# Three input tensors stored piece by piece for their DMAs, in a one-layer decoder kernel on eight cores

## The chip, the cores and the metric

The kernel runs on all 8 cores of one Trainium2 chip, each core computing 64 of the 512 tokens. There are no collectives. The metric is the time on the device, in microseconds, of the slowest of the eight cores. Every core has its own copy of every input in memory (the reference's arrays are laid out on the host before the launch, by copies and transposes alone).

## The reference, cut to what matters

```
h  = [16 meta tokens ; x]                      # 528 rows of 1024, float32
hn = rms_norm(h)
p  = hn @ W_in            # columns: c_q 256 | c_kv 128 | k_rope 32 | B 512 | C 512 | u 512
attn = multi-head latent attention (8 heads, from c_q, c_kv, k_rope), causal
conv = B * causal_depthwise_conv3(C * u)
h = h + concat(rms_norm(attn), rms_norm(conv)) @ W_out
# PEER: q = rms_norm(h) @ w_query; two halves scored against 128 keys each; per head the 16 best of 128*128 experts
h = h + sum_k gate_k * gelu(u[expert_k] . x) * v[expert_k]     # u, v: 16384 rows of 1024
y = rms_norm(h)[16:]
```

## The kernel before

Each core keeps the whole sequence of 528 positions for the keys and its own 64 tokens (with a halo of 2) for the rest. The model dimension of 1024 is cut into KD = 8 blocks of 128, which lie on the partitions.

What the first part does, in order. For each k of the 8 blocks, ScalarE squares x[k], VectorE multiplies it by the norm's gain, and TensorE multiplies it with the first weights (w_first: the 416 columns c_q, c_kv, k_rope). Then come the norms' statistics, the query and key paths of the attention, and, filled in between them in a fixed order, the convolution's matmuls (conv_cu for C and u, conv_b for B), which read w_conv. Then the output projection (w_out), the queries (w_query) and the scores against the keys.

What the second part does. VectorE chooses the 16 best experts for each of 4 pairs of heads. GpSimd gathers one expert for each of 128 (head, token) rows at a time: 8 KB a row (u and v next to each other), 1 MB a gather, 60 such gathers and 8 half ones for the last four. They land in a ring of 14 slots. VectorE forms the dot products of 8 gathers, ScalarE the gelu and the diagonal weights, TensorE adds the weighted v rows, and that frees the slots for the next gathers.

What orders the transfers. SyncE issues all plain loads on one queue, in the order of the code and mostly without waiting: small tables, then x[k] and w_first[k] in turn for 8 blocks (lines 298 and 299), more tables, then the convolution's weights in 12 pieces of 512 KB (load_conv, line 306) with w_uq, w_uk and limit between them, w_uv and w_out. Then two waits, w_out for the attention, small things and wq[0]; then a wait for the gate matmuls, since wq[1] to wq[3] lie where the convolution's weights were (line 333). GpSimd's gathers go on a queue of their own; both use the same 16 DMA engines of the core. The first gather waits for the first chosen expert, and from the 15th on each waits until its slot's row was added.

Of the kernel before, what the change touches and what calls it, by code (L numbers as in the profile page):

```python
# [21 lines left out]
L = T + META  # L22
# [4 lines left out]
KD = D // 128  # L27
# [3 lines left out]
DC = 512  # L31
# [15 lines left out]
FIRST = QL + KVL + ROPE  # L47
CONV_PARTS = 4
# [44 lines left out]
def build_program(nc):  # L93
# [3 lines left out]
    def dram(name, shape):  # L97
        return nc.dram_tensor(name, shape, f32, kind="ExternalInput").ap()

    small_d, limit_d = dram("small", (128, NSMALL)), dram("limit", (128, 2, KTILES))  # L100
    x_d = dram("x_cols", (128, KD, L))
    own_d, gain_d = dram("own_split", (128, HALF_D)), dram("final_gain", (2, HALF_D + 128))
    wfirst_d = dram("w_first", (128, KD, FIRST))
    ropek_d, ropeq_d = dram("rope_k", (128, KTILES, 2, ROPE)), dram("rope_q", (TOK, 2, ROPE))
    wuq_d, wuk_d, wuv_d = dram("w_uq", (128, 2, HEADS * (NOPE + ROPE))), dram("w_uk", (128, 4, KVL)), dram("w_uv", (128, HEADS * VDIM))
    wconv_d = dram("w_conv", (3, 128, KD, DC))
    wout_d = dram("w_out", (2, 128, 4, D))
    wq_d, keys_d = dram("w_query", (PAIRS, 128, KD, DC)), dram("keys", (128, 2, NK))
    experts_d = dram("experts", (NK * NK, 2 * D))
# [3 lines left out]
    with ctx:  # L113

        def sb(stack, name, shape, dt=f32):
            return stack.enter_context(nc.sbuf_tensor(name, shape, dt))
# [46 lines left out]
        w_conv = [sb(conv_weights, f"w_conv{n}", [128, KD, DC]) for n in range(3)]  # L163
# [6 lines left out]
        w_first = sb(first, "w_first_t", [128, KD, FIRST])  # L170
# [7 lines left out]
        x = sb(front, "x", [128, KD, XPAD])  # L178
# [59 lines left out]
        def sem(name):  # L238
            return ctx.enter_context(nc.semaphore(name))
# [4 lines left out]
        x_loaded, wfirst_loaded = [sem(f"x_loaded{k}") for k in range(KD)], [sem(f"wfirst_loaded{k}") for k in range(KD)]  # L244
        rope_loaded, wuq_loaded, wuk_limit_loaded, wuv_loaded = (
            sem("rope_loaded"), sem("wuq_loaded"), sem("wuk_limit_loaded"), sem("wuv_loaded"))
        wconv_loaded = [[sem(f"wconv_loaded{n}_{h}") for h in range(CONV_PARTS)] for n in range(3)]
# [46 lines left out]
        @block.sync  # L294
        def _(sp):
            sp.dma_start(small[:, 0:NGAINS], small_d[:, 0:NGAINS]).then_inc(gains_loaded, 16)
            for k in range(KD):
                sp.dma_start(x[:, k, 0:L], x_d[:, k, :]).then_inc(x_loaded[k], 16)  # L298
                sp.dma_start(w_first[:, k, :], wfirst_d[:, k, :]).then_inc(wfirst_loaded[k], 16)  # L299
            sp.dma_start(small[:, NGAINS:], small_d[:, NGAINS:]).then_inc(small_loaded, 16)  # L300
            sp.dma_start(rope_k[:, :, :, :], ropek_d).then_inc(rope_loaded, 16)  # L301
            sp.dma_start(rope_q[TOK:, :, :], ropeq_d).then_inc(rope_loaded, 16)

            def load_conv(n, h):
                ks = slice(KD // CONV_PARTS * h, KD // CONV_PARTS * (h + 1))
                sp.dma_start(w_conv[n][:, ks, :], wconv_d[n][:, ks, :]).then_inc(wconv_loaded[n][h], 16)  # L306

            load_conv(0, 0)
            load_conv(1, 0)
            sp.dma_start(w_uq[:, :, :], wuq_d).then_inc(wuq_loaded, 16)  # L310
            load_conv(0, 1)
            load_conv(1, 1)
            sp.dma_start(w_uk[:, :, :], wuk_d).then_inc(wuk_limit_loaded, 16)
            sp.dma_start(limit[:, :, :], limit_d).then_inc(wuk_limit_loaded, 16)
            for h in range(2, CONV_PARTS):
                load_conv(0, h)
                load_conv(1, h)
            for h in range(CONV_PARTS):
                load_conv(2, h)
            sp.dma_start(w_uv[:, :], wuv_d).then_inc(wuv_loaded, 16)  # L320
            sp.dma_start(w_out[1][:, :, :], wout_d[1]).then_inc(wout_loaded[1], 16)

            sp.wait_ge(kv_done, 1)
            sp.wait_ge(q_done, 1)
            sp.dma_start(w_out[0][:, :, :], wout_d[0]).then_inc(wout_loaded[0], 16)
            sp.dma_start(own[:, :], own_d).then_inc(own_loaded, 16)
            sp.dma_start(keys[:, :, :], keys_d).then_inc(keys_gain_loaded, 16)
            sp.dma_start(gain_halves[:, :], gain_d).then_inc(keys_gain_loaded, 16)
            sp.dma_start(wq[0][:, :, :], wq_d[0]).then_inc(wq_loaded[0], 16)

            sp.wait_ge(gates_done, 2)
            for n in range(1, PAIRS):
                sp.dma_start(wq[n][:, :, :], wq_d[n]).then_inc(wq_loaded[n], 16)
            sp.wait_ge(y_ready, 2)
            sp.dma_start(y_d, y_sb[:, :]).then_inc(y_stored, 16)
            sp.wait_ge(y_stored, 16)
# [803 lines left out]
def _rope_table(position):  # L1140

    inv = (1.0 / (np.float32(10000.0) ** (np.arange(0, ROPE, 2, dtype=np.float32) / np.float32(ROPE)))).astype(np.float32)
    angle = position.astype(np.float32)[..., None] * inv
    cos, sin = np.cos(angle), np.sin(angle)
    return np.stack([np.concatenate([cos, cos], -1), np.concatenate([-sin, sin], -1)], -2).astype(np.float32)


def _lay_out(x, meta_tokens, norm1_g, w_in, q_norm_g, w_uq, kv_norm_g, w_ukv, conv_w, conv_b, attn_out_g, conv_out_g,
             w_out, norm2_g, peer_w_query, peer_keys1, peer_keys2, peer_u, peer_v, final_g):
    c = np.ascontiguousarray  # L1150

    def columns(g):
        return g.reshape(-1, 128).T

    def by_k(w):
        return c(w.reshape(-1, 128, w.shape[-1]).transpose(1, 0, 2))

    def split(rows):
        return c(rows.reshape(-1, 2, HALF_D).transpose(1, 0, 2).reshape(-1, HALF_D))

    wi = w_in[0]
    o3 = QL + KVL + ROPE
    bcu = [wi[:, o3 + n * DC:o3 + (n + 1) * DC] for n in range(3)]
    q = w_uq[0].reshape(QL, HEADS, NOPE + ROPE)
    kv = w_ukv[0].reshape(KVL, HEADS, NOPE + VDIM)
    p = np.arange(128)
    constants = [np.eye(128), (p[:, None] % TOK == p[None, :] % TOK), np.tile(p, (128, 1)), np.ones((128, 1))]
    small = np.concatenate([columns(norm1_g[0]), columns(q_norm_g[0]), columns(kv_norm_g[0]), columns(attn_out_g[0]), columns(conv_out_g[0]),
                            columns(norm2_g[0]), columns(conv_w[0].reshape(-1)), columns(conv_b[0])]
                           + [a.astype(np.float32) for a in constants], 1)  # L1170
    seq = np.concatenate([meta_tokens, x[0]], 0)
    shared = {
        "small": c(small),
        "final_gain": c(np.concatenate([final_g.reshape(2, HALF_D), (p[None, :] // TOK == np.arange(2)[:, None]).astype(np.float32)], 1)),
        "w_first": by_k(wi[:, :o3]),
        "w_uq": by_k(np.concatenate([q[:, :, :NOPE].reshape(QL, -1), q[:, :, NOPE:].reshape(QL, -1)], 1)),
        "w_uk": c(kv[:, :, :NOPE].transpose(1, 2, 0).reshape(4, 128, KVL).transpose(1, 0, 2)),
        "w_uv": c(kv[:, :, NOPE:].reshape(KVL, -1)),
        "w_conv": np.stack([by_k(bcu[n]) for n in (1, 2, 0)]),
        "w_out": np.stack([by_k(w_out[0][:DC]), by_k(w_out[0][DC:])]),  # L1180
        "w_query": np.stack([by_k(peer_w_query[0][:, DC * n:DC * (n + 1)]) for n in range(PAIRS)]),
        "keys": c(np.stack([peer_keys1[0].T, peer_keys2[0].T], 1)),
        "experts": c(np.concatenate([peer_u[0], peer_v[0]], 1)),
    }
    maps = []
    for core in range(CORES):
        at = META + TOK * core

        order = (at - HALO + np.arange(L)) % L
        key_pos = np.concatenate([order[:T], np.zeros(MT, int), order[T:], np.zeros(128 - MT - META, int)])  # L1190

        places = np.stack([HALO + p % TOK, np.full(128, L - (at - HALO))], 1)
        maps.append(shared | {
            "x_cols": c(seq[order].T.reshape(KD, 128, L).transpose(1, 0, 2)),
            "own_split": split(seq[at:at + TOK]),
            "limit": (places[:, :, None] - 128 * np.arange(KTILES)).astype(np.float32),
            "rope_k": c(_rope_table(key_pos).reshape(KTILES, 128, 2, ROPE).transpose(1, 0, 2, 3)),
            "rope_q": _rope_table(at + np.arange(TOK)),
        })
    return maps  # L1200
# [12 lines left out]
```

## Time and profile before

| | |
|---|---|
| time, median of 3 runs | 296.62 us (296.06 to 296.99) |
| the profiled execution's own time | 296.61 us |
| its span, slowest core (core 5) | 294.8 us |
| spans of the eight cores | 292.4 to 294.8 us |
| busy share: PE, DVE, ACT, POOL | 59%, 52%, 23%, 22% |
| bytes moved by DMA on that core | 92.42 MB |
| DMA queue of GpSimd (gathers) | 67.11 MB |
| DMA queue of SyncE (plain loads) | 25.12 MB |

The span is counted from the first to the last instruction of the slowest core; 1.8 us of the execution lie around it. PE, DVE, ACT, POOL and SP are TensorE, VectorE, ScalarE, GpSimd and SyncE. All stretches below are microseconds from the start of the span, and the core is number 5 unless another is named. Most matmuls have one line, 344, the line of a helper, so they are told apart by the tiles that they read.

### The profile page before, as it was taken

The page shows a single profiled execution, that of the slowest core. Times are in us where ns is not written, and L with a number is a line of the kernel's source. Part 1 is how long each engine was busy: PE and PEld are TensorE (multiplying, and loading weights), DVE is VectorE, ACT ScalarE, POOL GpSimd, SP SyncE. Part 2 cuts the span into 40 slices and gives each one's busy share as a digit, 9 for nine tenths or more (in the row PEclk, how much of TensorE's full clock was granted, in tenths as well). Part 3 has the DMA queues.
Part 4 walks back from the last instruction along what each step waited for, and adds up shares of the span by engine and source line. Part 5 has one row for each costly group of instructions (what it writes and reads, how often), then busy time and mean ns, then how long its engine had stood idle before and what let it go on. Part 6 is the DMA issues. An engine that isn't in the chain of part 4 may idle for free.

```text
span 294.8 us, 2944 instructions; the slowest of 8 cores (292.4 to 294.8 us)
## 1 busy us (share of the span) xinstructions
PE 174.9 (59%) x996; PEld 83.5 (28%) x996; DVE 153.1 (52%) x457; ACT 67.3 (23%) x173; POOL 64.3 (22%) x72
## 2 busy tenths in 40 slices
PE   7898999999961003980893490092058029008494
PEld 3675345556651001360262120020012002002121
DVE  2555564444573337965894697343335353353551
ACT  2336324611142002031305240120030020003123
POOL 0000000000177100630270162055016106303300
PEclk9999999999995555785587576567557658857979
DMA  6999999999999999999999999999999999999951
GB/s 134 284 287 297 315 329 325 326 338 331 320 320 316 325 352 332 332 327 345 333 345 335 333 330 338 329 345 338 332 320 346 332 337 335 332 336 330 322 218 39
DMA packets 16227, 92.42 MB, mean 313 GB/s; under 512 B 2130, under 2 KB 3538, under 8 KB 7764
## 3 DMA queue, kind: packets, MB, share of 16 engines
q0 software_dynamic: 9792, 67.11, 67.6%
q1 hardware_dynamic: 6420, 25.12, 27.2%
q8 instruction: 8, 0.13, 0.2%
q14 instruction: 7, 0.06, 0.1%
HBM read 91.96 MB, written 0.26 MB: 313 GB/s over the span
## 4 chain that ended last, share of the span: by engine, by line
DMA 55%; PE 26%; SPq 6%; DVE 5%; issue 2%; ACT 2%; POOL 2%; DVEq 0%
DMA ring<-experts,expert 49%; PE Q L344 25%; DMA w_conv<-w_conv 6%; DVE ring L1104 3%; POOL ring L822 2%; SPq L298 2%; SPq L299 2%; SPq L306 1%; ACT w_diag L663 1%; PE Q L483 1%; ACT acts L663 1%; DVE weight L1112 1%; PE Q L408 0%; SPq L300 0%; SPq L301 0%
## 5 line engine op out<-in xcount | busy, mean ns | idle before, releaser
L344 PE MATMUL Q<-ring,w_diag 128*64 128x512 f32 x256 | 78.2, 778 | 108.4 <-ACT w_diag L663 108.4
L1104 DVE CUSTOM_DVE_ANT_0 ring<-ring,Q 128x1024 f32<-128x1024 f32 x64 | 77.2, 1219 | 86.9 <-DMA ring<-experts,expert 85.4
L822 POOL DMA_INDIRECT ring<-experts,expert x60 | 56.6, 943 | 194.5 <-PE Q L344 106.0
L344 PEld LDWEIGHTS Q<-ring,w_diag 128*64 128x64 f32 x256 | 22.1, 176 | 162.2 <-ACT w_diag L663 126.9
L663 ACT ACTIVATE acts<-dots,ss 128x8 f32<-128x8 f32 (+1 forms) x9 | 2.7, 300 | 122.3 <-DVEq L1107 122.3
L663 ACT ACTIVATE w_diag<-small_t,weight 128x64 f32<-128x64 f32 x64 | 17.8, 338 | 18.2 <-PE Q L344 15.2
L344 PE MATMUL Q<-w_conv,x 128*32 128x512 f32 (+1 forms) x96 | 17.7, 601 | 1.1 <-DMA w_conv<-w_conv 1.1
L344 PE MATMUL Q<-wq,hT 128*64 128x128 f32 x256 | 16.6, 290 | 0.0
L344 PEld LDWEIGHTS Q<-wq,hT 128*64 128x64 f32 x256 | 15.5, 147 | 2.8 <-issue 2.8
L663 ACT ACT_TABLE_LOAD x12 | 15.4, 1283 | 0.9 <-PEq L1208 0.7
L344 PE MATMUL Q<-w_first_t,x 128*128 128x160 f32 (+2 forms) x96 | 14.2, 325 | 1.1 <-DMA w_first_t<-w_first 1.1
L344 PEld LDWEIGHTS Q<-w_first_t,x 128*128 128x128 f32 (+1 forms) x96 | 10.8, 171 | 4.9 <-issue 2.7
L832 POOL DMA_INDIRECT ring<-experts,half_row x8 | 7.5, 935 | 16.8 <-PE Q L344 15.2
L863 DVE TENSOR_SCALAR x<-x,small_t 128x528 f32<-128x528 f32 x8 | 4.0, 495 | 10.7 <-ACT sq L663 10.6
L663 ACT ACTIVATE sq<-x 128x528 f32<-128x528 f32 x8 | 5.1, 643 | 13.0 <-DMA x<-x_cols 13.0
L663 ACT ACTIVATE q_sb<-Q,ss 128x128 f32<-128x128 f32 x8 | 2.8, 364 | 21.7 <-PE Q L344 21.7
L344 PE MATMUL Q<-junk 128*128 128x512 f32 x8 | 6.2, 951 | 1.5 <-DVE junk L851 1.5
L344 PEld LDWEIGHTS Q<-w_conv,x 128*32 128x32 f32 (+1 forms) x96 | 4.6, 118 | 8.5 <-issue 4.3
L1104 DVE DVE_READ_ACCUMULATOR2_ANT dots<- 128x1 f32 x64 | 5.3, 82 | 0.0
L663 ACT ACTIVATE probs<-shifted,row_neg 128x528 f32<-128x528 f32 x4 | 2.9, 735 | 8.7 <-DVE row_neg L941 8.7
L344 PE MATMUL Q<-cT,q_lat 128*128 128x264 f32 x16 | 4.4, 399 | 0.0
L591 PE MATMUL Q<-small_t,q_sb 128*128 128x128 f32 x8 | 2.7, 348 | 2.9 <-ACT q_sb L663 2.9
(190 smaller groups left out, 178.1 us busy)
## 6 DMA issues: line engine op xcount, KB each, us to landing
wq<-w_query SPq DMA_DIRECT2D x4, 2048.0 KB, 28.3
w_conv<-w_conv SPq DMA_DIRECT2D x12, 512.0 KB, 17.5
x<-x_cols SPq DMA_DIRECT2D x8, 264.0 KB, 8.2
w_out_conv<-w_out SPq DMA_DIRECT2D x1, 2048.0 KB, 25.2
w_out_att<-w_out SPq DMA_DIRECT2D x1, 2048.0 KB, 31.1
w_first_t<-w_first SPq DMA_DIRECT2D x8, 208.0 KB, 8.0
ring<-experts,expert POOLq DMA_INDIRECT x60, 23.2
w_uq_t<-w_uq SPq DMA_DIRECT2D x1, 768.0 KB, 12.3
```

The costliest lines, as they stand in the source:

```text
L298: sp.dma_start(x[:, k, 0:L], x_d[:, k, :]).then_inc(x_loaded[k], 16)
L299: sp.dma_start(w_first[:, k, :], wfirst_d[:, k, :]).then_inc(wfirst_loaded[k], 16)
L306: sp.dma_start(w_conv[n][:, ks, :], wconv_d[n][:, ks, :]).then_inc(wconv_loaded[n][h], 16)
L344: return nc.tensor.matmul(out, lhsT, rhs, start=start, stop=stop)
L483: nc.tensor.transpose(bank(2, 0)[:, 128 * t:128 * (t + 1)], probs[:, i % 2, 128 * t:128 * (t + 1)], ident)
L591: nc.tensor.transpose(turned_query(side), q_sb[:, side, :], ident).then_inc(query_turned, 1)
L663: return nc.scalar.activation(to, src, f, **kw)
L822: nc.gpsimd.indirect_dma_start(ring[:, n % SLOTS, :], None, experts_d, bass.IndirectOffsetOnAxis(ap=expert[:, p, j:j + 1], axis=0)).then_i ...
L832: nc.gpsimd.indirect_dma_start(ring[:, n % SLOTS, D * h:D * (h + 1)], None, halves_d, bass.IndirectOffsetOnAxis(ap=half_row[:, h, i:i + 1] ...
L863: V.tensor_scalar(x[:, k, 0:L], x[:, k, 0:L], vec(V_G1, k), None, ALU.mult).then_inc(x_ready, 1)
L1104: V.tensor_tensor_reduce(out=ring[:, i % SLOTS, 0:D], in0=ring[:, i % SLOTS, 0:D], in1=Q[0][:, :], scale=1.0, scalar=0.0, op0=ALU.mult, op ...
L1112: V.scalar_tensor_tensor(weight[:, p, part], acts[:, p, part], gate_inv[:, p:p + 1], gate[:, p, part], ALU.mult, ALU.mult).then_inc(weight ...
```

## The change

The arrays x_cols, w_first and w_conv get another layout in memory. Before, x_cols and w_first were stored with the partition first: the 8 blocks of one partition lay behind each other, and a load of one block read 128 rows with the other seven blocks' rows between them. Now the block comes first, and one load reads one contiguous region. w_conv was stored for each of its 3 parts as 128 partitions of 8 blocks; it is now cut further into the 4 pieces in which it is loaded, two blocks each. The host lays them out accordingly. The tiles in SBUF, the sizes of the transfers and their order in the code are as before, and the order of the instructions is the same on all five engines.

```diff
-    x_d = dram("x_cols", (128, KD, L))
+    x_d = dram("x_cols", (KD, 128, L))
-    wfirst_d = dram("w_first", (128, KD, FIRST))
+    wfirst_d = dram("w_first", (KD, 128, FIRST))
-    wconv_d = dram("w_conv", (3, 128, KD, DC))
+    wconv_d = dram("w_conv", (3, CONV_PARTS, 128, KD // CONV_PARTS, DC))
...
-                sp.dma_start(x[:, k, 0:L], x_d[:, k, :]).then_inc(x_loaded[k], 16)
-                sp.dma_start(w_first[:, k, :], wfirst_d[:, k, :]).then_inc(wfirst_loaded[k], 16)
+                sp.dma_start(x[:, k, 0:L], x_d[k]).then_inc(x_loaded[k], 16)
+                sp.dma_start(w_first[:, k, :], wfirst_d[k]).then_inc(wfirst_loaded[k], 16)
...
-                sp.dma_start(w_conv[n][:, ks, :], wconv_d[n][:, ks, :]).then_inc(wconv_loaded[n][h], 16)
+                sp.dma_start(w_conv[n][:, ks, :], wconv_d[n][h]).then_inc(wconv_loaded[n][h], 16)
...
-        "w_first": by_k(wi[:, :o3]),
+        "w_first": c(wi[:, :o3].reshape(KD, 128, FIRST)),
...
-        "w_conv": np.stack([by_k(bcu[n]) for n in (1, 2, 0)]),
+        "w_conv": c(np.stack([bcu[n].reshape(CONV_PARTS, KD // CONV_PARTS, 128, DC) for n in (1, 2, 0)]).transpose(0, 1, 3, 2, 4)),
...
-            "x_cols": c(seq[order].T.reshape(KD, 128, L).transpose(1, 0, 2)),
+            "x_cols": c(seq[order].T.reshape(KD, 128, L)),
```

L is 528, FIRST is 416, DC is 512, CONV_PARTS is 4, and all elements are float32.

## Rows read from the trace of the kernel before

**Rows 1.** The page: busy, DMA in 40 slices (tenths), the two large queues.
```profile
PE 174.9 (59%) x996; PEld 83.5 (28%) x996; DVE 153.1 (52%) x457; ACT 67.3 (23%) x173; POOL 64.3 (22%) x72
...
DMA  6999999999999999999999999999999999999951
...
q0 software_dynamic: 9792, 67.11, 67.6%
q1 hardware_dynamic: 6420, 25.12, 27.2%
```

**Rows 2.** The chain of waits in order of time: start, us, what.
```profile
88.88 24.21 DMA ring<-experts,expert
...
119.48 19.20 DMA ring<-experts,expert
```

**Rows 3.** Stretches of core 5: us, busy (x instructions), PEclk, DMA share, GB/s.
```profile
4.00:8.00 4.00, 4.00 (x10) 1.82 (x9) 0.49 (x1) 0.64 (x1) 0.00 (x0) 1.00 0.81 228
8.00:20.00 12.00, 10.91 (x77) 8.50 (x76) 6.67 (x12) 4.10 (x7) 0.00 (x0) 1.00 0.99 290
20.00:31.50 11.50, 10.71 (x70) 5.79 (x68) 6.10 (x22) 6.36 (x21) 0.00 (x0) 1.00 0.99 288
31.50:47.80 16.30, 15.65 (x88) 7.43 (x87) 8.99 (x29) 5.26 (x11) 0.00 (x0) 1.00 1.02 326
47.80:68.90 21.10, 21.09 (x156) 12.18 (x156) 11.06 (x42) 8.06 (x18) 0.00 (x0) 1.00 1.00 333
...
90.00:250.00 160.00, 71.58 (x332) 27.48 (x332) 89.14 (x257) 26.55 (x75) 47.50 (x51) 0.63 0.99 335
```

**Rows 4.** First gather; issues of wq[1..3]; the last one's issue and landing.
```profile
79.19 1.07 POOL L822 DMA_INDIRECT ring<-experts,expert  x1 [78.74 <-DVE expert L1057]
...
56.77 1.51 SPq L333 DMA_DIRECT2D wq<-w_query  x3
...
L333 SPq DMA_DIRECT2D wq<-w_query x1: 617/617/617, 57.7 to 57.7; - x1
...
DMA to landing us min/median/max: 32.6/32.6/32.6
```

**Rows 5.** DMA issues of the page: count, KB each, median us to landing.
```profile
w_conv<-w_conv SPq DMA_DIRECT2D x12, 512.0 KB, 17.5
x<-x_cols SPq DMA_DIRECT2D x8, 264.0 KB, 8.2
...
w_first_t<-w_first SPq DMA_DIRECT2D x8, 208.0 KB, 8.0
```

**Rows 6.** Stretches of core 4 (two rows), then of core 1.
```profile
8.00:20.00 12.00, 10.59 (x75) 8.27 (x74) 6.85 (x13) 4.50 (x7) 0.00 (x0) 1.00 0.98 276
20.00:31.50 11.50, 11.17 (x74) 6.48 (x72) 6.53 (x23) 5.74 (x20) 0.00 (x0) 1.00 1.01 315
...
8.00:20.00 12.00, 11.60 (x83) 9.02 (x83) 7.73 (x14) 4.50 (x7) 0.00 (x0) 1.00 0.98 304
```

**Rows 7.** Issue and time to landing: two convolution pieces, then w_uv.
```profile
L306 SPq DMA_DIRECT2D w_conv<-w_conv x1: 640/640/640, 19.1 to 19.1; - x1
...
DMA to landing us min/median/max: 14.9/14.9/14.9
...
L306 SPq DMA_DIRECT2D w_conv<-w_conv x1: 798/798/798, 27.8 to 27.8; - x1
...
DMA to landing us min/median/max: 20.0/20.0/20.0
...
L320 SPq DMA_DIRECT2D w_uv_t<-w_uv x1: 1094/1094/1094, 28.7 to 28.7; - x1
...
DMA to landing us min/median/max: 19.9/19.9/19.9
```

**Rows 8.** Page groups: matmuls on convolution and first weights, idle before, releaser.
```profile
L344 PE MATMUL Q<-w_conv,x 128*32 128x512 f32 (+1 forms) x96 | 17.7, 601 | 1.1 <-DMA w_conv<-w_conv 1.1
...
L344 PE MATMUL Q<-w_first_t,x 128*128 128x160 f32 (+2 forms) x96 | 14.2, 325 | 1.1 <-DMA w_first_t<-w_first 1.1
```

## The prediction

> **What bounds the kernel now.** I began with the page's busy shares and slices [rows 1]. No compute engine is full: PE has 59% of the span, DVE 52%. The line to see is the one for DMA: its digit is 9 from the second slice to the 38th. The transfers are the resource that is never idle. The queue lines split them: 67.11 MB are the expert rows that GpSimd gathers, 25.12 MB is what SyncE loads (weights, x, keys).
>
> The chain of waits [rows 2] agrees for the second half. From 88.88 us on it is made of waits for gathered rows, 24.21 us the first and then 19.20, with 6.4 us of DVE, ACT and PE between the two, and that pattern repeats to the end. While that short stretch runs, other gathers are still moving: the long stretch 90 to 250 has a DMA share of 0.99 at 335 GB/s [rows 3]. In the first half the chain is PE work and queue issues, which would point at TensorE. I don't take it as the bound there, for this reason: when the first gather is issued, at 79.19 us, the loads of SyncE are not done. The last of them, wq[3], is issued at 57.66 and lands 32.6 us later, at 90.3 [rows 4]. For 11 us both kinds share the 16 engines. So the end is fixed by a sum of bytes, not by when PE is ready: whatever TensorE finishes earlier only puts gathers earlier into a queue that is full. In the other direction the same overlap gives 1:1 credit: DMA time saved before 80 us takes bytes out of that overlap, the gathers get the engines sooner, and the end moves by as much, until the overlap is used up.
>
> What is queued ahead of wq[1..3] is also deep enough. They are issued from 56.77 us on, when the second gate matmuls are done [rows 4]. Without them (6.29 MB) and the output, SyncE's queue has 18.6 of its 25.12 MB. By 47.8 us the stretches of rows 3 have moved 0.91 + 3.48 + 3.31 + 5.31 = 13.0 MB, so 5.6 MB are left, which at 333 GB/s last until about 64.6. The queue would have to be 7 to 8 us quicker before it ran dry there.
>
> **The change part by part.** No instruction is added, removed or moved on any engine, and no wait. 28 of SyncE's 46 transfers keep their size, their destination and their shape (128 rows of 2,112 bytes for x, 1,664 for the first weights, 4,096 for the convolution); only the distance between the rows in memory changes, from 16,896, 13,312 and 16,384 bytes to the row's own length. So the count of packets and the bytes stay. Those 28 carry 8 x 264 KB + 8 x 208 KB + 12 x 512 KB = 2.16 + 1.70 + 6.29 = 10.16 MB [rows 5]. The whole question is at what rate these 10.16 MB move now and then.
>
> The rates now, core 5 [rows 3]: 290 GB/s in 8 to 20 us, where only x and first weights are in flight; 288 in 20 to 31.5, where four convolution pieces (2.10 MB of the 3.31 MB moved, 63%) share it with w_uq, w_uk and tables; 326 in 31.5 to 47.8, the other eight pieces; then 333 for w_out and w_query (rows of 16 KB, next to each other in memory) and 335 for gathered rows of 8 KB. Other cores spread around that: 276 on core 4 and 304 on core 1 in 8 to 20, 315 on core 4 in 20 to 31.5 [rows 6].
>
> Ceiling, if every changed byte went at 335:
> x and first weights: 12 x (1 - 290/335) = 1.61 us.
> Four convolution pieces: 11.5 x (1 - 288/335) = 1.61, of which 63% is 1.02 us.
> Eight convolution pieces: 16.3 x (1 - 326/335) = 0.44 us.
> Together 3.07 us. The stretch 4 to 8 us stands at 228 GB/s with a share of only 0.81; if that too were the rows' distance it holds 4 x (1 - 228/335) = 1.28 more, 4.35 in all.
>
> How much of it belongs to the distance is not in the trace, so I bound it. For it: landings. Pieces with distance between rows land further apart than neighbours without. On core 5 the convolution piece issued at 19.13 landed at 34.03 and the last, issued at 27.83, at 47.83: seven pieces, 3.67 MB, in 13.8 us, 266 GB/s. Right behind them w_uv (0.26 MB, rows of 2 KB, no distance) took 0.74 us, 354 GB/s [rows 7]. Against it: landing is the slowest of 16 engines, and by bytes moved the same stretch shows 326, so landings spread while the engines are full. And the low stretch of 20 to 31.5 holds w_uq and w_uk, which have no distance. Small rows alone could be the reason that x is slower: 2 KB rows at 290, 4 KB at 326, 16 KB at 333.
>
> I take half of the first two terms, 0.8 + 0.5, and nothing of the third, whose rate is already near the best row: 1.3 us. The sum is made against the profiled execution's own 296.61 us (span 294.8 and 1.8 around it), which is the median of the runs, 296.62. Forecast: 296.6 - 1.3 = 295.3 us.
>
> PE's own gain is no term. On core 5 its matmuls wait 1.1 us for a piece of the first weights and 1.1 for convolution pieces [rows 8], 2.2 us in all; if all vanished, the first gather would start 2.2 us earlier, into the overlap.
>
> By the Trainium skill, "DMA: Bandwidth & Descriptors", section on latency and other measured facts, the distance between rows costs rate only when it is a large power of two: it states 207 GB/s at 512 KiB against 214 for the full rate, and falls only from 2 MiB on. The distances here are 13 to 17 KB; by that page the convolution's 16 KiB would be worth at most those 3%, 0.6 us of its 19.8, and the sum would be 296.0.
>
> The same page, in its section on why small descriptors are slow, says each packet carries a fixed few cycles on the engine's inner bus whatever the addresses. That speaks against the change: the packets stay as small as they were, and if this is the whole of the low rates in rows 3, nothing comes back and the sum is 296.6. The order 290, 326, 333 by row length fits it.
>
> **Rivals.**
> No difference (296.6). The engines are held by the size of the rows, and the memory doesn't care for the distance. For: the order of rates by row length, and 288 in a stretch where a third of the bytes had no distance. Against: w_uv with 2 KB rows lands at 354 next to 266. Gain between 0 and 0.9 us.
> Slower (299.0). Now the 16 engines read inside one block of 0.21 to 0.52 MB at a time instead of across 1.7 to 2.2 MB, and crowd into the same part of the memory. Place: the eight convolution pieces and x. Price: the eight pieces at the 288 of the stretch with w_uq, 4.19 MB in 14.6 us instead of 12.9, is 1.7; x and first weights at 276, the lowest of the rows, 3.87 MB in 14.0 instead of 13.3, is 0.7; 2.4 in all. It decides once the 10.16 MB take 0.9 us more than their 13.3 + 7.3 + 12.9 = 33.5 us, that is under 295 GB/s on the whole. Against: w_out and w_query are such blocks and run at 333, though with longer rows.
> All of it (293.6 to 292.3): the three terms whole, 3.0, and with the start 4.3. The overlap of 11 us would hold even this. For: only the landings.
> A gain that is lost (296.6, too): the queue of SyncE finishes before the gathers start and the engines run idle. It needs more than 7 us saved, more than the highest ceiling; I give it nothing of its own.
>
> **How the numbers follow.** A measurement of this kernel can tell about 0.3%, 0.9 us, from no change: faster is under 295.7, slower above 297.5. Partial gain, 0.9 to 2.6 us: 0.39. All of it: 0.08. No difference: 0.37. Slower: 0.16. So faster 0.47, same 0.37, slower 0.16. The partial gain is the likeliest by a thin margin over no difference; its own range is 294.0 to 295.7. The range leaves out most of "all of it" and the upper part of "slower": 293.7 to 297.8.
>
> **What would show it.** Right: DMA's rate on 8 to 20 us at about 305 to 315 (all cores together, not core 5 alone), on 20 to 31.5 over 300, the last wq landing 1.3 us earlier counted from the first gather's issue, and the waits for gathered rows unchanged in length but for the first. If rates rise and the end doesn't move, my reading that DMA time is credited 1:1 is wrong. If the rates are the same and the end moves, the start (4 to 8 us) or the spread between cores did it, since the slowest of eight sets the time and the cores stand from 292.4 to 294.8 now. If the landings of convolution pieces come closer but the bytes per second don't change, only the spread between the engines was mended, and PE alone has something from it.

## The result, and the profile after

The changed kernel takes 295.13 us, median of 20 runs (294.1 to 297.75); the kernel before took 296.8 in the 20 runs beside it (295.73 to 298.4). The ratio is 0.994, with a 95% interval of 0.9925 to 0.9956: faster by 0.6%, some 1.7 us. The forecast was 295.3. A few executions of the kernels below ran some per cent longer, with a lower granted clock on some cores (302.5 us against 292.9 in one of them); the ratios leave these out.

The page of the changed kernel (busy DMA in 40 slices; the two large queues: packets, MB, share; two groups of matmuls with the idle time before them; three DMA issues with the median time to landing):

```profile
DMA  6999999999999999999999999999999999999950
...
q0 software_dynamic: 9792, 67.11, 67.6%
q1 hardware_dynamic: 6420, 25.12, 26.9%
...
L344 PE MATMUL Q<-w_conv,x 128*32 128x512 f32 (+1 forms) x96 | 16.5, 600 | 0.0
...
L344 PE MATMUL Q<-w_first_t,x 128*128 128x160 f32 (+2 forms) x96 | 14.2, 324 | 0.0
...
w_conv<-w_conv SPq DMA_DIRECT2D x12, 512.0 KB, 16.9
x<-x_cols SPq DMA_DIRECT2D x8, 264.0 KB, 7.7
...
w_first_t<-w_first SPq DMA_DIRECT2D x8, 208.0 KB, 7.8
```

Packets and bytes are those of before [rows 1]. The engines are as full. SyncE's queue holds them for 26.9% of the span instead of 27.2%, a difference that says little: a second pair of traces, taken later, has 26.9% for both kernels. TensorE's waits of 1.1 us for each of the two kinds of weights [rows 8] are gone.

The same stretches of core 5 as in [rows 3] (us, busy of PE, PEld, DVE, ACT, POOL, PEclk, DMA share, GB/s), then the first gather, and the first two long waits of the chain:

```profile
4.00:8.00 4.00, 4.00 (x10) 1.80 (x9) 0.49 (x1) 0.64 (x1) 0.00 (x0) 1.00 0.82 265
8.00:20.00 12.00, 12.00 (x86) 9.42 (x85) 7.78 (x14) 4.51 (x7) 0.00 (x0) 1.00 0.96 299
20.00:31.50 11.50, 10.68 (x73) 6.00 (x69) 6.01 (x23) 5.74 (x20) 0.00 (x0) 1.00 0.95 308
31.50:47.80 16.30, 16.12 (x97) 8.97 (x100) 9.56 (x31) 6.44 (x14) 0.00 (x0) 1.00 1.02 330
47.80:68.90 21.10, 21.06 (x162) 11.63 (x157) 10.69 (x40) 6.88 (x16) 0.00 (x0) 1.00 0.99 324
...
76.39 1.07 POOL L822 DMA_INDIRECT ring<-experts,expert  x1 [75.94 <-DVE expert L1057]
...
86.08 24.36 DMA ring<-experts,expert
...
116.63 19.37 DMA ring<-experts,expert
```

Against [rows 3] the rate rises in each of the first four stretches: 228 to 265, 290 to 299, 288 to 308, 326 to 330. The cores differ by several per cent in one stretch, so the means over the eight cores are the safer reading: 206 to 226, 290 to 297, 301 to 314, 327 to 331. The fifth stretch falls, on core 5 from 333 to 324 and on the mean from 332 to 325, which gives back about 0.4 us. The waits for gathered rows have their old length [rows 2], and both begin 2.8 us earlier on this core.

The landings, core 5 (issue of the fifth convolution piece, of the last, and of w_uv, each with its time to landing):

```profile
L306 SPq DMA_DIRECT2D w_conv<-w_conv x1: 607/607/607, 16.6 to 16.6; - x1
...
DMA to landing us min/median/max: 15.9/15.9/15.9
...
L306 SPq DMA_DIRECT2D w_conv<-w_conv x1: 582/582/582, 26.7 to 26.7; - x1
...
DMA to landing us min/median/max: 17.8/17.8/17.8
...
L320 SPq DMA_DIRECT2D w_uv_t<-w_uv x1: 582/582/582, 27.4 to 27.4; - x1
...
DMA to landing us min/median/max: 17.9/17.9/17.9
```

The fifth lands at 32.5, the last at 44.5: seven pieces in 12.1 us, 1.73 us a piece, where [rows 7] had 13.8 us, 1.97 a piece. Worked out in the same way for all eight cores, with landings read to 0.1 us:

| mean over the eight cores | before | after |
|---|---|---|
| last piece of the first weights lands | 19.9 | 19.3 |
| us between landings of convolution pieces 5 to 12 | 1.93 (1.84 to 2.02) | 1.65 (1.57 to 1.73) |
| w_uv lands | 48.2 | 45.2 |
| wq[0] lands | 68.6 | 65.9 |
| first gather issued | 78.4 | 77.1 |
| 8th dot product starts | 112.5 | 110.1 |
| 64th dot product starts | 281.8 | 280.1 |

A lead of 3.0 us when w_uv is in, 2.5 when the first eight gathers are used, 1.7 at the 64th dot product.

By bytes the lead is much smaller. Summed over the queues and the mean of the cores, the changed kernel is ahead by 0.9 us (at 335 GB/s) when 47.8 us have passed, by 0.4 to 0.6 us between 69 and 90, and by 0.8 at 150; the cores' scatter makes each of these uncertain by about 0.2. The two profiled executions themselves are 0.8 us apart (296.61 and 295.78).

What moved most is when the slowest engine is done. The trace holds, for each transfer, the 16 moments at which the 16 DMA engines report their share as done; the last of them is the landing. Mean time from the first to the last of the 16, over the eight cores:

| | 5th convolution piece | 12th |
|---|---|---|
| before | 4.3 us | 7.3 us |
| after | 3.4 us | 3.9 us |

Before, the engines drift apart from piece to piece. The first of the 16 moves on by 1.50 us a piece and the last by 1.93; after, these are 1.58 and 1.66.

### The profile page after: what moved, and what is told of

Same layout as the page of the kernel before. It is cut to its first block, busy times and chain, and to the rows that moved or that the text cites. A ratio compares the mean times of both kernels' runs of the same rounds, so it can differ in the third digit from the quotient of the medians.

```text
span 294.0 us, 2944 instructions; the slowest of 8 cores (291.0 to 294.0 us)
## 1 busy us (share of the span) xinstructions
PE 174.9 (59%) x996; PEld 84.4 (29%) x996; DVE 153.0 (52%) x457; ACT 67.1 (23%) x173; POOL 64.2 (22%) x72
## 3 DMA queue, kind: packets, MB, share of 16 engines
q1 hardware_dynamic: 6420, 25.12, 26.9%
## 4 chain that ended last, share of the span: by engine, by line
DMA 54%; PE 29%; DVE 5%; SPq 4%; issue 2%; ACT 2%; POOL 2%; DVEq 0%
DMA ring<-experts,expert 50%; PE Q L344 27%; DMA w_uq_t<-w_uq 5%; DVE ring L1104 3%; POOL ring L822 2%; SPq L298 1%; SPq L299 1%; ACT w_diag L663 1%; PE Q L483 1%; ACT acts L663 1%; DVE weight L1112 1%; SPq L306 0%; PE Q L408 0%; DVE topi L1032 0%; PE Q L559 0%
## 5 line engine op out<-in xcount | busy, mean ns | idle before, releaser
L344 PE MATMUL Q<-ring,w_diag 128*64 128x512 f32 x256 | 79.3, 787 | 109.3 <-ACT w_diag L663 109.3
L1104 DVE CUSTOM_DVE_ANT_0 ring<-ring,Q 128x1024 f32<-128x1024 f32 x64 | 77.3, 1220 | 87.3 <-DMA ring<-experts,expert 86.3
L344 PE MATMUL Q<-w_conv,x 128*32 128x512 f32 (+1 forms) x96 | 16.5, 600 | 0.0
```

What stands on the lines that cost most here:

```text
L344: return nc.tensor.matmul(out, lhsT, rhs, start=start, stop=stop)
L1104: V.tensor_tensor_reduce(out=ring[:, i % SLOTS, 0:D], in0=ring[:, i % SLOTS, 0:D], in1=Q[0][:, :], scale=1.0, scalar=0.0, op0=ALU.mult, op ...
```

## The experiments

Each ratio is to the kernel before on the same chip, with its 95% interval. The runs come in three groups, in which the kernel before took 293.2, 298.0 and 298.3 us, so times and moments of different groups are compared with care or not at all.

**Which of the tensors.** First only the convolution's weights.

```diff
-    wconv_d = dram("w_conv", (3, 128, KD, DC))
+    wconv_d = dram("w_conv", (3, CONV_PARTS, 128, KD // CONV_PARTS, DC))
...
     (x_cols and w_first as before)
```

> Only the convolution's weights are stored piece by piece; x and the first weights as before. Theory A (DMA time is credited 1:1, the twelve convolution pieces carry most of it: between limit's landing and w_uv's landing the mean over cores fell from 16.1 to 13.9 us): landings of the convolution pieces as close as in the changed kernel, w_uv 2.2 us or more earlier than before, ratio to before 0.995 to 0.997. Theory B (the early PE start, set by x and first weights, carries the gain): ratio 0.998 to 1.000.

Measured 0.9964 (0.9944 to 0.9984). Mean step between landings 1.65 us, as in the changed kernel. w_uv lands at 44.3; in the kernel with the early start below, which belongs to this group and has the transfers of before, it lands at 47.0. The ratio lies in theory A's range and outside theory B's, whose edge the interval just touches.

Then only x and the first weights.

```diff
-    x_d = dram("x_cols", (128, KD, L))
+    x_d = dram("x_cols", (KD, 128, L))
-    wfirst_d = dram("w_first", (128, KD, FIRST))
+    wfirst_d = dram("w_first", (KD, 128, FIRST))
...
     (w_conv as before)
```

> Only x and the first weights are stored piece by piece. Theory A: the last first-weight piece lands 0.6 us earlier (19.9 to 19.3), the convolution's pieces stay spread as before, ratio 0.998 to 0.999, and the two halves add up to the whole. Theory B: the whole gain, ratio 0.994 to 0.996, with the first gather issued 1.3 us earlier.

Measured 0.9972 (0.9952 to 0.9992). The last first-weight piece lands at 18.2, a full microsecond before the other kernel's 19.2, and the convolution's step is 1.86 us, nearly as before. The ratio lies between the ranges of the two theories and its interval reaches into both, so this run alone doesn't part them. The first gather is issued at 77.5 here and at 76.4 with the convolution's weights alone. The product of the two ratios is 0.9936, the whole change's. So the gain seems to have two parts, about 0.8 us (0.2 to 1.4) from x and the first weights and about 1.1 us (0.5 to 1.6) from the convolution's weights. Theory B, that the early start of TensorE by x and the first weights carries it all, is the less likely by both runs: by the first run's ratio, and by the first gather, which the convolution's weights alone brought to the earlier moment.

**Is it the bytes or the start of the gathers?** The changed kernel, the start delayed:

```diff
+                for _ in range(10 if p == 0 and side == 0 else 0):
+                    mm(key_bank[side][:, 0:128], qT[:, side, :], keys[:, side, :], True, True)
                 mm(key_bank[side][:, 0:128], qT[:, side, :], keys[:, side, :], True, True).then_inc(keys_scored, 1)
```

> The changed kernel with ten more matmuls (the same scores written over again) ahead of the first expert's choice, so that the first gather is issued 2 to 3 us later than in the changed kernel, that is 1 us later than before. Theory A (a sum of bytes sets the end): time as the changed kernel, ratio to before 0.994 to 0.996. Theory C (the start of the gathers sets the end): the gain is gone, ratio 1.000 or more.

Measured 0.9991 (0.9966 to 1.0017). The gain is gone, or at most a third of a per cent is left, though every transfer of the front was as quick as in the changed kernel (step 1.60 us, w_uv at 44.1). My theory had this as impossible. The trace of this kernel on core 5 shows the place (matmuls added ahead of the choice, first gather, then the stretches 76 to 80 and 80 to 90 with the DMA share and GB/s at the end):

```profile
73.66 2.92 PE L344 MATMUL Q<-keys_t,qT 128*128 128x128 f32 x24
...
78.17 1.07 POOL L824 DMA_INDIRECT ring<-experts,expert  x1 [77.72 <-DVE expert L1059]
...
76.00:80.00 4.00, 4.00 (x44) 2.60 (x42) 3.31 (x18) 0.00 (x0) 1.07 (x1) 1.00 0.90 307
80.00:90.00 10.00, 5.38 (x62) 3.77 (x61) 6.80 (x35) 2.28 (x4) 7.66 (x8) 0.93 0.96 277
```

and of the changed kernel, core 5, the same two stretches:

```profile
76.00:80.00 4.00, 4.00 (x44) 2.26 (x42) 3.62 (x21) 0.95 (x2) 2.13 (x3) 1.00 0.99 328
80.00:90.00 10.00, 4.57 (x56) 3.65 (x50) 5.13 (x25) 3.69 (x8) 7.84 (x9) 0.73 1.00 319
```

On the mean of eight cores 80 to 90 us falls from 324 to 271 GB/s. That is 0.53 MB less in those ten microseconds, 1.6 us at 335 GB/s: about the size of the loss, though the two traces are of different groups.

One thing limits what this run tells. Its first gather comes at 78.7 (mean), and no trace of the kernel before was taken in this group. The same ten matmuls delay the start by 2.1 us in the next group, and the change moves it by 1.3, which puts the kernel before at about 77.9 here; the edit of the early start below, which moves it by 1.9 us in the next group and gives 76.5 here, puts it at 78.4. By these two estimates the start in this run is not the old one but 0.3 to 0.8 us later.

The other direction, in the kernel before:

```diff
                 for k in ks:
                     pe.wait_ge(wconv_loaded[2][k // (KD // CONV_PARTS)], 16)
+                    if 3 <= k < KD - 1:
+                        continue
...
```

> The kernel before without the matmuls of the convolution's B gate for blocks 3 to 6 (16 matmuls of 128x512, which leaves that part of the computation out), waits and transfers as they were: TensorE reaches the choice of experts 3 to 3.7 us earlier, the transfers are untouched. Theory A: no gain beyond 0.3%, since the gathers come earlier into a full queue. Theory C: ratio 0.988 to 0.990.

Measured 0.9992 (0.9972 to 1.0011): nothing that can be measured, at most 0.8 us. The first gather was issued at 76.5 (mean), 1.4 to 1.9 us earlier than in the kernel before by the two estimates above, and not the 3 to 3.7 us that I named; where the rest went was not traced. In the kernel before, an earlier start alone brings nothing that these runs can tell from zero.

That left a new theory, D: SyncE's transfers run out at nearly the moment when the gathers begin. A group on one chip tested it. The kernel before and the changed one as they are:

> The kernel before, for its trace on the same chip as the next three. Every theory: ratio 1.000, its gathers start 1 to 2 us later than those of the changed kernel.

> The changed kernel on the same chip as the next two. Every theory: ratio 0.992 to 0.996.

The kernel before has its trace from one execution; the changed one gave 0.9929 (0.9903 to 0.9956), with a first gather at 77.3 against 78.6, and the same narrowing of the engines (12th piece, first to last of the 16: 6.9 us before, 4.0 after). Then the ten matmuls in the kernel before:

> The kernel before with ten more matmuls ahead of the first expert's choice, gathers 2 us later, transfers of the front untouched. Theory A (only the bytes count, 11 us of overlap cover a later start): ratio 0.999 to 1.001. Theory D (the transfers that are left and the gathers' start meet at nearly the same moment; a start that is later by 2 us leaves the engines under-used in 76 to 90 us): ratio 1.003 to 1.007, and the bytes per second of 80 to 90 us fall from 323 to under 300.

Measured 1.0061 (1.0032 to 1.0089): a start 2.1 us later (80.75) costs 1.8 us. Core 5 of this kernel, and behind it core 5 of the kernel before on this chip, first gather and 80 to 90 us:

```profile
80.16 1.07 POOL L824 DMA_INDIRECT ring<-experts,expert  x1 [79.71 <-DVE expert L1059]
...
80.00:90.00 10.00, 6.63 (x75) 4.43 (x70) 7.28 (x42) 2.28 (x4) 7.01 (x8) 0.94 0.94 290
```

```profile
79.06 1.07 POOL L822 DMA_INDIRECT ring<-experts,expert  x1 [78.62 <-DVE expert L1057]
...
80.00:90.00 10.00, 6.73 (x64) 3.88 (x60) 6.29 (x36) 2.28 (x4) 6.90 (x9) 0.86 0.94 313
```

Over eight cores the stretch falls from 317 to 278 GB/s. The packets of the two queues, in stretches of 2 us and as the mean of the eight cores, show what lies behind it (a packet counts in the stretch in which it starts, so a share can pass 1):

| stretch, us | 78:80 | 80:82 | 82:84 | 84:86 | 86:88 | 88:90 |
|---|---|---|---|---|---|---|
| kernel before: SyncE's queue, GB/s | 308 | 258 | 111 | 37 | 16 | 1 |
| both queues, GB/s | 314 | 286 | 341 | 329 | 311 | 318 |
| DMA share | 0.96 | 0.86 | 0.94 | 1.01 | 0.98 | 0.99 |
| ten matmuls more: SyncE's queue, GB/s | 306 | 259 | 145 | 32 | 6 | 2 |
| both queues, GB/s | 312 | 260 | 270 | 322 | 282 | 255 |
| DMA share | 0.92 | 0.69 | 0.77 | 1.01 | 1.01 | 0.95 |

SyncE's queue runs down between 80 and 84 us, in both kernels at the same time, and if the gathers aren't there yet the engines are idle. Theory D holds and A doesn't. D doesn't cover the whole loss: in bytes, the idle engines of 80 to 84 account for some 0.6 of the 1.8 us, and about as much goes in 86 to 90, where the engines are busy and yet move only 282 and 255 GB/s. No run here shows why. Last of this group, the changed kernel with the 16 matmuls left out (the edit of the early start above):

> The changed kernel without the 16 matmuls of the B gate for blocks 3 to 6 (left out of the computation). Alone, in the kernel before, this gave nothing (0.9992). Theory A: as the changed kernel, 0.993 to 0.996. Theory D: since the transfers are now early too, the earlier start is worth something, ratio 0.988 to 0.992, under that of the changed kernel.

Measured 0.9915 (0.9883 to 0.9946) beside 0.9929 (0.9903 to 0.9956). The point lies where D puts it, but the intervals overlap to a large part: inconclusive. The first gather came 1.9 us earlier (75.4), the 64th dot product 0.7 us.

**What in the layout does it?** First the convolution's rows apart by a distance that is no power of two, still not neighbours:

```diff
-    wconv_d = dram("w_conv", (3, 128, KD, DC))
+    wconv_d = dram("w_conv", (3, 128, KD * DC + 320))
...
```

> The kernel before with the convolution's rows 17,664 bytes apart (16,384 and 1,280 of padding) instead of 16,384; x and first weights as before. Theory P (it is the power of two in the distance that holds engines up): landings of the eight later pieces as close as in the changed kernel, ratio 0.995 to 0.998, as with the convolution's weights piece by piece (0.9964). Theory N (rows must be neighbours in memory): landings as before, about 1.9 us a piece, ratio 0.999 to 1.001.

Measured 0.9962 (0.9938 to 0.9987), step 1.75 us. Then four times as far, a power of two:

```diff
-    wconv_d = dram("w_conv", (3, 128, KD, DC))
+    wconv_d = dram("w_conv", (128, 4, KD, DC))
...
-                sp.dma_start(w_conv[n][:, ks, :], wconv_d[n][:, ks, :]).then_inc(wconv_loaded[n][h], 16)
+                sp.dma_start(w_conv[n][:, ks, :], wconv_d[:, n, ks, :]).then_inc(wconv_loaded[n][h], 16)
```

> The kernel before with the convolution's rows 65,536 bytes apart, four times as far and still a power of two. Theory P: the pieces land further apart than before, over 2 us each, ratio 1.002 to 1.010. Theory N: as before, neighbours or not is all that counts, ratio 0.999 to 1.001.

Measured 0.9968 (0.9946 to 0.9991), step 1.75 us. Both theories fall. Padding alone brings the gain of the contiguous form within what can be measured, which speaks against "rows must be neighbours"; and a greater power of two does so as well, against "a power of two holds the engines up". Both layouts keep the engines together: from the first to the last of the 16 it is 4.4 and 4.6 us at the 12th piece, where the kernel before has 6.9 and 7.3 in its two traces. The landings of core 5 with the rows 65,536 bytes apart, pieces 5 and 12:

```profile
L306 SPq DMA_DIRECT2D w_conv<-w_conv x1: 565/565/565, 19.2 to 19.2; - x1
...
DMA to landing us min/median/max: 14.4/14.4/14.4
...
L306 SPq DMA_DIRECT2D w_conv<-w_conv x1: 972/972/972, 27.3 to 27.3; - x1
...
DMA to landing us min/median/max: 17.9/17.9/17.9
```

33.6 to 45.2: 1.66 a piece on this core. Steps of the eight cores by layout, mean (lowest to highest):

| distance of the 4 KB rows | step, us | ratio to before |
|---|---|---|
| 16,384 bytes, before | 1.93 (1.84 to 2.02); 1.91 (1.74 to 2.14) in the second group | 1 |
| 17,664 bytes | 1.75 (1.62 to 1.93) | 0.9962 |
| 65,536 bytes | 1.75 (1.66 to 1.86) | 0.9968 |
| 4,096 bytes, alone | 1.65 (1.50 to 1.78) | 0.9964 |

The distance 16,384 is the worst of the four by the landings and by the time. Neighbours are the best by the landings, and that holds within one group too: the next kernel, of the same group as 17,664 and 65,536, has neighbours and a step of 1.59. Between these three the time can't tell. Two variants of the changed kernel more, both against what distance or length could still give:

```diff
-    wq_d, keys_d = dram("w_query", (PAIRS, 128, KD, DC)), ...
+    wq_d, keys_d = dram("w_query", (128, PAIRS, KD, DC)), ...
...
```

> The changed kernel with the queries' weights 65,536 bytes from row to row instead of 16,384; rows of 16 KB as before. If distance hurts whatever the row's length: w_query lands later by over 1 us in sum over its four loads, ratio 0.996 to 1.000. If long rows don't care: ratio as the changed kernel, 0.992 to 0.995.

Measured 0.9937 (0.9915 to 0.9958), with wq[0] landing at 65.9, against 65.8 for the changed kernel in the second group: rows of 16 KB, 65,536 bytes apart, cost nothing that can be seen.

```diff
-    wconv_d = dram("w_conv", (3, CONV_PARTS, 128, KD // CONV_PARTS, DC))
+    wcu_d = dram("w_cu", (CONV_PARTS, 128, 2, KD // CONV_PARTS, DC))
+    wb_d = dram("w_b", (CONV_PARTS, 128, KD // CONV_PARTS, DC))
...
-                sp.dma_start(w_conv[n][:, ks, :], wconv_d[n][h]).then_inc(wconv_loaded[n][h], 16)
+                sp.dma_start(w_cu[:, h], wcu_d[h]).then_inc(wconv_loaded[0][h], 16)
...
```

> The changed kernel with the pieces for C and u stored and loaded together: four transfers of 1 MB with rows of 8 KB instead of eight of 512 KB with rows of 4 KB. If the rest of the low rate in 20 to 45 us is the length of the rows or the number of transfers: 333 GB/s there, w_uv lands 0.5 to 1 us earlier than in the changed kernel, ratio 0.990 to 0.993. If not: as the changed kernel, or up to 0.2% slower, since TensorE has to wait for 1 MB before its first C and u matmuls.

Measured 0.9940 (0.9916 to 0.9965). w_uv lands at 45.0; in the kernel just above, of the same group and with the convolution's pieces as in the changed kernel, it lands at 45.2. The first gather is issued at 77.9 against 77.2 there. So the longer rows and fewer transfers brought 0.1 us of the 0.5 to 1 that I gave them, and the later start, which I put down to TensorE's wait for a whole megabyte, cost nothing that the time shows: no version here that computes the whole beats the changed kernel.

## Why the prediction was right or wrong

**The bound.** Transfers bound the kernel: right. The engines are as full after as before, TensorE's earlier start alone gave nothing (0.9992). But it is right in one direction only, as a later start costs time (below).

**The rate of x and the first weights.** The term was half the ceiling, 0.8 us. Alone they give 0.28% of 293.2, 0.8 us (0.2 to 1.4). The mean of the cores rose from 290 to 297 on 8 to 20 us, less than the 305 to 315 that I named; by bytes as much came in 4 to 8 us (206 to 226), which I had kept for the upper end only. The size came out, then, but not in the place from which it was worked out.

**The convolution's weights.** The term was 0.5 us, all of it from the first four pieces and nothing from the other eight. Alone the convolution's weights give 0.36%, 1.1 us (0.5 to 1.6), so the term was probably too small by half. By bytes it was well put: on the mean of the cores 20 to 31.5 us gained 0.5 us and 31.5 to 47.8 gained 0.2. What it left out is the landings. They fell from 1.93 to 1.65 us a piece, and 1.9 of the 3.0 us of lead at w_uv arise between the 4th piece (31.1 to 30.2) and the 12th (47.2 to 44.4), in stretches where the bytes per second moved by 1%. The two agree once the 16 engines are seen one by one: from the first to the last of them it was 7.3 us at the 12th piece and is 3.9. I had named this as a sign, "only the spread between the engines was mended, and PE alone has something from it", and that is what these stretches show. TensorE waits for the last engine, so it got its weights sooner and the first gather came earlier. That the rest of the 1.1 us came by this way is argued, not shown.

**The cover of 11 us, and "PE's own gain is no term".** Wrong, and it is the lesson of this case: this is the step of the prediction that failed. I took the landing of wq[3] at 90.3 as a sign that SyncE's queue had 11 us of work left when the gathers began. But it lands late because gathers share the engines with it. Counted in bytes as for wq[1..3], the queue without its output would run dry at about 83 us if it had the engines alone (25.12 less 0.26 MB, of which 13.0 by 47.8, the rest at 333 GB/s); the gathers come one every 1.2 us from 81.5 on (core 5), each of 1.05 MB, 3.1 us at 335 GB/s. The table of the two queues above shows it: in the kernel before SyncE's queue falls from 308 to 37 GB/s from 78:80 to 84:86. So there is no reserve for a later start. Two microseconds later cost 1.8 (1.0061), where by my reading 11 us of overlap would have covered them.

The other half of the step, that DMA time saved is credited 1:1, was not tested by itself. With the quicker transfers and a start some 0.3 to 0.8 us later than before, the time was that of before within 0.3% (0.9991). At the price of 1.8 us for 2.1, that delay would cost 0.3 to 0.7 us, so the transfers alone would be worth some 0.6 to 1.0 us of the 1.7, and with the interval of that run neither none nor all of it is excluded. The change moved both, the front's pieces and the first gather (78.4 to 77.1), and brought 1.7 us where I had 1.3 from the transfers alone. That the sum came so near is in part luck: the change also brought an earlier start, which I had put down as worth nothing, and the convolution's term was too small. Of the signs that I had named, the last wq landing came 1.0 us earlier counted from the first gather (10.6 to 9.6 us), not 1.3, and the rate in 20 to 31.5 was over 300 on the mean of the cores already before the change (301), so it could show nothing.

**The rule of the Trainium skill on distance** ("DMA: Bandwidth & Descriptors", latency and other measured facts). It reads as a matter of large powers of two, from 2 MiB on, and by it the convolution's 16 KiB was worth at most 3% of its stretch, 0.6 us (an estimate; the stretch is 20.2 us by the prediction's own terms, 7.3 and 12.9, and not 19.8, which changes nothing). The trace doesn't agree: 16,384 bytes is slower than 17,664, 65,536 and 4,096 by 0.18 to 0.28 us on a piece of 1.9. The measurement decides: 1.1 us (0.5 to 1.6), and at a distance far below the page's. Its advice, pad by a few KiB or lay the tile out in one piece, is borne out here even so, with 1,280 bytes of padding.

**The fixed price of a packet** (the same page, why small descriptors are slow). It would have left the sum at 296.6. Packets stayed 6,420 and time went, so it isn't the whole of the low rates; with rows of 8 KB for C and u, and 576 packets fewer, w_uv landed only 0.1 us earlier than in a kernel of the same group, so little of it can be left there.

**Rivals.** No difference and slower fell. Why 16,384 bytes should be the worst of four distances, and drive the engines apart, stays open: engine order, the pairing of C and u pieces 2 MB apart (the variants changed that as well), or where the arrays begin in memory could each be the reason. No run here tells them apart.

## What to carry to other kernels

When two queues share the engines, the last landing of one doesn't tell how much work it has left: count its bytes and the rate. If one queue runs dry about when the other begins, an earlier start alone may bring nothing while a later one costs nearly its whole length (here 1.8 us for 2.1); test it by delaying the start by two microseconds. A transfer has landed when the slowest of its 16 engines is done, so bytes per second can stand still while landings move by microseconds: read both. Store what a DMA reads as one block, or at least pad its rows: it changes no instruction's work, and one block brought 0.6% here, padding the convolution's rows alone 0.4%.

## What was not expected of the hardware

The distance between rows of 4 KB mattered at 16,384 bytes (1.93 us a piece of 512 KB) and not in the order of its size: 1.75 at 17,664, 1.75 at 65,536, 1.65 at 4,096. Where it cost time the 16 engines had drifted apart (6.8 to 7.4 us from the first to the last at the 12th piece in five traces, against 3.1 to 4.6 in eight with the other three distances), while the bytes per second of 31.5 to 47.8 us differed by 1% (327 and 331). Rows of 16 KB showed no loss at a distance of 65,536 (0.9937). Gathers that start as the other queue runs out moved 255 to 282 GB/s for some microseconds with the engines busy, against 335 later on.
